# Three of a recurrent mixer's four projections by seven half products, with the sums on GpSimd

**Profile.** One profiled execution on the slowest core, in us unless ns is written; L12 is line 12 of the kernel. 1 busy time (PEld: TensorE's weight loads), 2 busy tenths in 40 slices (PEclk: granted clock), 3 DMA queues, 4 the chain that ended last, 5 costly groups with the idle time before them and its releaser, 6 DMA issues.

```text
span 1947.9 us, 22033 instructions
## 1 busy us (share of the span) xinstructions
PE 1905.6 (98%) x8622; PEld 992.4 (51%) x8622; DVE 796.5 (41%) x2049; ACT 432.1 (22%) x885; POOL 87.5 (4%) x116
## 2 busy tenths in 40 slices
PE   8999999999999899999999999999989999999999
PEld 6886644444444335544455444444433564564565
DVE  4643354222121143445636422212114538886663
ACT  2000111011111124166311111111102532214553
POOL 0000000000000010022100000000002000000000
PEclk9999999999999999999999999999999999999999
DMA  9805689999999993220478999999999431120000
GB/s 359 189 27 230 245 342 406 428 426 428 427 428 428 423 362 130 82 86 1 183 289 333 408 427 426 428 428 427 428 423 360 159 131 44 44 87 1 12 12 23
DMA packets 49703, 512.24 MB, mean 263 GB/s; under 512 B 5424, under 2 KB 7600, under 8 KB 19760
## 3 DMA queue, kind: packets, MB, share of 16 engines
q1 hardware_dynamic: 41136, 480.77, 60.5%
q0 software_dynamic: 8448, 29.89, 4.0%
HBM read 484.29 MB, written 26.35 MB: 262 GB/s over the span
## 4 chain that ended last, share of the span: by engine, by line
PE 89%; DMA 4%; DVE 3%; ACT 2%; issue 1%; POOL 1%; SPq 0%; DVEq 0%; ACTq 0%
PE ps L1135 21%; PE ps L1179 10%; PE ps L1102 8%; PE ps L545 6%; PE ps L2007 6%; PE ps L1552 6%; PE ps L756 5%; DMA ring<-in_wexp 4%; PE ps L1720 4%; PE ps L2341 3%; PE ps L1751 2%; PE ps L2381 2%; PE ps L2198 1%; PE ps L1204 1%; PE ps L2362 1%; PE ps L2403 1%
## 5 line engine op out<-in xcount | busy, mean ns | idle before, releaser
L1135 PE MATMUL ps<-ring,arena 128*48 128x512 f32 x1472 | 386.5, 601 | 13.3 <-issue 12.5
L1148 DVE TENSOR_TENSOR arena<-arena,ps 48x512 f32<-48x512 f32 x64 | 44.1, 690 | 423.1 <-ACT arena L1142 422.9
L1135 PEld LDWEIGHTS ps<-ring,arena 128*48 128x48 f32 x1472 | 111.1, 124 | 207.8 <-issue 206.0
L1135 PE MATMUL ps<-arena 128*48 128x512 f32 x576 | 183.8, 594 | 0.9 <-issue 0.9
L1102 PEld LDWEIGHTS ps<-arena,h 128*128 128x128 f32 x1024 | 158.8, 190 | 46.2 <-issue 46.2
L1179 PE MATMUL ps<-ring,arena 128*48 128x512 f32 x768 | 173.4, 593 | 4.4 <-DMA ring<-in_wexp 3.2
L1102 PE MATMUL ps<-arena,h 128*128 128x192 f32 (+1 forms) x1024 | 174.8, 325 | 0.0
L1142 ACT ACTIVATE arena<-ps 48x512 f32<-48x512 f32 x64 | 37.8, 590 | 440.6 <-PE ps L1135 440.6
L2007 PE MATMUL ps<-ring,arena 128*128 128x512 f32 (+3 forms) x384 | 132.7, 500 | 0.8 <-DVE arena L383 0.8
L756 PE MATMUL ps<-ring,arena 128*128 128x512 f32 x256 | 112.8, 595 | 0.1
L1552 PE MATMUL ps<-ring,arena 128*128 128x512 f32 x256 | 112.1, 593 | 0.0
(11 more groups left out here) (307 smaller groups left out, 2291.2 us busy)
## 6 DMA issues: line engine op xcount, KB each, us to landing
ring<-in_wexp SPq DMA_DIRECT2D x134, 2048.0 KB, 19.7
arena<-in_wexp SPq DMA_DIRECT2D x52, 2048.0 KB, 16.6
ring<-in_wall SPq DMA_DIRECT2D x25, 2048.0 KB, 11.8
ring<-in_wexp SPq DMA_DIRECT2D x12, 1024.0 KB, 14.7
y_d<-arena POOLq DMA_DIRECT2D x60, 192.0 KB, 7.1
yo_d<-arena SPq DMA_DIRECT2D x2, 4032.0 KB, 56.6
ring<-in_wall SPq DMA_DIRECT2D x3, 1536.0 KB, 7.2
xs_d<-h POOLq DMA_DIRECT2D x8, 512.0 KB, 9.4
```

The source lines that it names most:

```text
L1135: mm = pe.matmul(outs[m], xeT[:, e_ // 4 % 2, k, e_ % 4 * CAP:(e_ % 4 + 1) * CAP], ws[m][:, k, :], start=(k == 0), stop=(k == KT - 1))
L1148: dve.tensor_tensor(hh[0:CAP, e_ % 2, :], sl[0:CAP, e_ % 2, :], banks[1][64:64 + CAP, :], ALU.mult).then_inc(S["hh"], 1)
```

**Timings so far.**

- median of 3 runs: 1955.05 us (1953.64 to 1956.87)
- the profiled execution: 1949.75 us, of which the span 1947.9
- TensorE matmul busy: 1905.6 us, 98% of the span
- VectorE busy: 796.5 us, 41%
- ScalarE busy: 432.1 us, 22%
- GpSimd busy: 87.5 us, 4%
- the second mixer, from its first product to the output projection: 777.2 to 945.1 us

**Task.**

```python
def rglru_mixer(xn, w_in, conv_w, conv_bias, w_rg, b_rg, w_ig, b_ig, lam, w_out):
    y_branch, u = jnp.split(xn @ w_in, 2, axis=-1)
    y_branch = jax.nn.gelu(y_branch)
    u = depthwise_conv(u, conv_w, (2, 1)) + conv_bias
    ...
    h = (rglru_direction(uh, w_rg[0], b_rg[0], w_ig[0], b_ig[0], lam[0], False)
         + rglru_direction(uh, w_rg[1], b_rg[1], w_ig[1], b_ig[1], lam[1], True))
    return (y_branch * h) @ w_out
```

**Modification.** Three of the four projections (u = 1, 2, 3 in the new code) become seven half products. A half product is 2 column blocks x 4 contraction blocks of 128x128, by 256 tokens: 8 matmuls of 256 columns into one bank; eight of them would be a plain projection. With the weight quarters A11, A12, A21, A22 and the input quarters X11 to X22, GpSimd forms S1 = A21 + A22, S2 = S1 - A11, A11 - A21 in place of A21, and A12 - S2 in place of A12 (this fourth one after product 3 has read A12), each 128x1024; once for all three it forms T1, T2, T4 and one more in place of X12. ScalarE copies product 1 into P1, and VectorE forms the four output quarters from P1 and the other products with seven additions of 128x512 (`dve_added`). For unit 1 they go to `up4`, from which the convolution reads; for units 2 and 3 into `yT`, where ScalarE's gelu works in place.

The order changes as well. The half products run as 1, 3, 2, 5, 4, 7, 6. Product 1 of unit 2 + d stands behind gate block c = 5 in place of a column block behind c = 3, the other six behind the gates. On ScalarE the gelus wait for VectorE's additions. On VectorE the last half has its additions between the scans, and the products with y, which stood behind each scan, stand behind all four. A planned slot `b_sums` (no load) holds the sums of units 2 and 3, so unit 3 goes to the slot of unit 1.

```diff
-            plan(("b", q), W[next(wat)], UNIT, ("b_mm", 4 * q + 4))
+            plan(("b", q), W[next(wat)], UNIT, ("b_mm", 4 + 7 * q))
...
+        plan("b_sums", None, UNIT, ("b_mm", 25), ("a_rd", 35 + 21))
...
+        def pe_fast(pe, u, r):
...
+            if r == 7:
+                pe.wait_ge(S["a_rd"], B_ADDED[u, "C11"])
+                pe.wait_ge(S["a_sum"], B_SUM[u, 4])
...
+            for c in range(2):
+                for k in range(4):
+                    mm = pe.matmul(b_bank(u, r)[:, c, :], a[:, k, c * P:(c + 1) * P], x[:, k, :], start=(k == 0), stop=(k == 3))
+            mm.then_inc(S["b_mm"], 1)
...
+        def dve_added(dve, u, z):
...
+            name, r, out = {"C11": ("P1", 3, y[:, 0:2, LO]), "U2": ("P1", 2, kept["U2"]), "V": ("U2", 5, kept["V"]), "U3": ("U2", 4, kept["U3"]),
+                            "C22": ("U3", 5, y[:, 2:4, HI]), "C12": ("V", 7, y[:, 0:2, HI]), "C21": ("U3", 6, y[:, 2:4, LO])}[z]
...
+            dve.tensor_tensor(out, kept[name], b_bank(u, r), ALU.add).then_inc(S["a_rd"], 1)
...
+            pool.tensor_tensor(S1, A21, A22, ALU.add).then_inc(S["a_sum"], 1)
+            pool.wait_ge(S["a_sum"], B_SUM[u, 1])
+            pool.tensor_tensor(S2, S1, A11, ALU.subtract).then_inc(S["a_sum"], 1)
+            pool.tensor_tensor(A21, A11, A21, ALU.subtract).then_inc(S["a_sum"], 1)
...
# TensorE, in each direction
-                    if c == 3:
-                        pe_project(pe, 2 + d, 0, 1)
-                pe_project(pe, 2 + d, 1)
+                    if c == 5:
+                        pe_fast(pe, 2 + d, 1)
+                for r in B_ORDER[1:]:
+                    pe_fast(pe, 2 + d, r)
...
# ScalarE
-                for c4 in range(4):
-                    c = 4 * d + c4
-                    act.wait_ge(S["b_mm"], 8 + c + 1)
-                    act.activation(yT[:, c, :], banks[c % 4][:], ACT.Gelu_apprx_tanh).then_inc(S["by"], 1)
+                y = b_out(2 + d)
+                for z, blocks, toks, n in (("C12", slice(0, 2), slice(0, 512), 2), ("C22", slice(2, 4), HI, 0), ("C21", slice(2, 4), LO, 2)):
+                    act.wait_ge(S["a_rd"], B_ADDED[2 + d, z])
+                    o = act.activation(y[:, blocks, toks], y[:, blocks, toks], ACT.Gelu_apprx_tanh)
...
# VectorE, in the last half of each direction
+                    if hf == 1:
+                        dve_added(dve, 2 + d, "C11")
+                        dve_added(dve, 2 + d, "U2")
...
+                        if hf == 1 and cc == 2:
+                            dve_added(dve, 2 + d, "V")
+                        if hf == 1 and cc == 3:
+                            dve_added(dve, 2 + d, "U3")
+                            dve_added(dve, 2 + d, "C22")
...
-                            st.wait()
-                            product(c)
+                    if hf == 1:
+                        dve_added(dve, 2 + d, "C12")
+                    if d == 1 and hf == 1:
+                        st.wait()
+                        product(4)
+                        product(5)
+                    if hf == 1:
+                        dve_added(dve, 2 + d, "C21")
+                    if d == 1 and hf == 1:
+                        product(6)
+                        product(7)
...
# GpSimd
-            for k in range(12):
+            pool_weight_sums(pool, 1)
+            pool_token_sums(pool)
+            pool_last_sum(pool, 1)
+            pool_weight_sums(pool, 2)
+            for k in range(8):
+                gated(k)
+            pool_last_sum(pool, 2)
+            pool_weight_sums(pool, 3)
+            for k in range(8, 12):
                 gated(k)
...
+            pool_last_sum(pool, 3)
```

More of the change, by code:

```diff
@@ L1704, in build @@
         bI = [ar(18432, 4, 512), scr[:, 2048:4096].rearrange("p (k s) -> p k s", k=4)]
+        B_ORDER = (1, 3, 2, 5, 4, 7, 6)
+        B_SUM = {("T", 1): 28, ("T", 2): 29, ("T", 4): 30, ("T", 3): 31}
+        B_SUM.update({(u, z): 24 + n for u, ns in ((1, (1, 2, 3, 8)), (2, (9, 10, 11, 12)), (3, (13, 14, 15, 16))) for z, n in zip((1, 2, 3, 4), ns)})
+        B_ADDED = {(u, z): 35 + 7 * (u - 1) + n + 1 for u in (1, 2, 3) for n, z in enumerate(("C11", "U2", "V", "U3", "C22", "C12", "C21"))}
+        b_T = arena[:, AR:AR + 3072].rearrange("p (z k s) -> p z k s", z=3, k=4)
@@ new lines, in build, with b_at, b_bank, b_sums @@
+        up4 = ar(12288, 4, 516)
+        def b_at(u, r):
+            return 4 + 7 * (u - 1) + B_ORDER.index(r) + 1
+        def b_bank(u, r):
+            return banks[4 if (u, r) == (3, 6) else (b_at(u, r) - 5) % 4][:].rearrange("p (c s) -> p c s", c=2)
+        def b_sums(u):
+            room = ar(4096, 4096) if u == 1 else units["b_sums"].ap
+            S1, S2 = (room[:, 1024 * z:1024 * z + 1024].rearrange("p (k n) -> p k n", k=4) for z in range(2))
+            P1, U2, V, U3 = (room[:, 2048 + 512 * z:2560 + 512 * z].rearrange("p (c s) -> p c s", c=2) for z in range(4))
+            return S1, S2, dict(P1=P1, U2=U2, V=V, U3=U3)
@@ new lines, in pool_weight_sums @@
+        def pool_weight_sums(pool, u):
+            w = w8(("b", u))
+            A11, A21, A22 = w[:, 0:4, LO], w[:, 0:4, HI], w[:, 4:8, HI]
+            S1, S2, _ = b_sums(u)
+            pe_unit(pool, ("b", u))
+            if u == 1:
+                pool.wait_ge(*M("tmm", 0, 8))
+            if u == 2:
+                for name, v in units["b_sums"].before:
+                    pool.wait_ge(S[name], v)
+            if u == 3:
+                pool.wait_ge(S["b_mm"], b_at(2, 5))
+            pool.tensor_tensor(S1, A21, A22, ALU.add).then_inc(S["a_sum"], 1)
+            pool.wait_ge(S["a_sum"], B_SUM[u, 1])
+            pool.tensor_tensor(S2, S1, A11, ALU.subtract).then_inc(S["a_sum"], 1)
+            pool.tensor_tensor(A21, A11, A21, ALU.subtract).then_inc(S["a_sum"], 1)
@@ L1708, in sp_mixer_b @@
                 sp_load(sp, key)
[L1710 to L1721, removed]
         def pe_mixer_b(pe):
@@ L1737, in pe_mixer_b @@
             pe.wait_ge(*M("pl_t", 0, 8))
-            pe_project(pe, 0, 2)
-            pe_project(pe, 1)
+            for c4 in range(2, 4):
+                for k in range(KT):
+                    mm = pe.matmul(banks[c4][:], w[:, k, c4 * P:(c4 + 1) * P], xT[:, k, :], start=(k == 0), stop=(k == KT - 1))
+                mm.then_inc(S["b_mm"], 1)
+            for r in B_ORDER:
+                pe_fast(pe, 1, r)
             for d in range(2):
@@ L1752, in pe_mixer_b @@
                         mm.then_inc(S["b_gm"], 1)
-                    if c == 3:
-                        pe_project(pe, 2 + d, 0, 1)
-                pe_project(pe, 2 + d, 1)
+                    if c == 5:
+                        pe_fast(pe, 2 + d, 1)
+                for r in B_ORDER[1:]:
+                    pe_fast(pe, 2 + d, r)
         def act_mixer_b(act):
-            for c in range(8):
+            for c in range(4):
                 act.wait_ge(S["b_mm"], c + 1)
@@ L1806, in dve_mixer_b @@
             dve.memset(ar(22528, 1032), 0.0).then_inc(S["set"], 1)
+            for at in (0, 514):
+                st.did(dve.memset(up4[:, :, at:at + 2], 0.0))
             for c in range(8):
-                j = c % 2
-                dve.wait_ge(S["bu"], c + 1)
-                st.did(dve.tensor_scalar(uc[:, c, :], up[:, j, 0:512], cb[:, c, 0:1], cs("cbias")[:, c:c + 1], ALU.mult, ALU.add))
+                src = up[:, c % 2, :] if c < 4 else up4[:, c - 4, :]
+                if c < 4:
+                    dve.wait_ge(S["bu"], c + 1)
+                if c == 4:
+                    for z in ("C11", "U2", "V", "U3", "C22", "C12"):
+                        dve_added(dve, 1, z)
+                    dve.wait_ge(S["a_rd"], B_ADDED[1, "C12"])
+                if c == 6:
+                    dve_added(dve, 1, "C21")
+                    dve.wait_ge(S["a_rd"], B_ADDED[1, "C21"])
+                st.did(dve.tensor_scalar(uc[:, c, :], src[:, 0:512], cb[:, c, 0:1], cs("cbias")[:, c:c + 1], ALU.mult, ALU.add))
                 for m in range(1, 4):
                     st.wait()
-                    o = dve.scalar_tensor_tensor(uc[:, c, :], up[:, j, m:m + 512], cb[:, c, m:m + 1], uc[:, c, :], ALU.mult, ALU.add)
+                    o = dve.scalar_tensor_tensor(uc[:, c, :], src[:, m:m + 512], cb[:, c, m:m + 1], uc[:, c, :], ALU.mult, ALU.add)
                     if m < 3:
@@ L1832, in dve_mixer_b @@
                         dve.scalar_tensor_tensor(bT[:, cc, :], x1, 1.0, bT[:, cc, :], ALU.add, ALU.mult).then_inc(S["b_tM"], 1)
+                    if hf == 1:
+                        dve_added(dve, 2 + d, "C11")
+                        dve_added(dve, 2 + d, "U2")
+                    if d == 0 and hf == 0:
+                        dve.wait_ge(S["uct"], 8)
                     for cc in range(4):
```

63 lines of the change are left out of this document (60 added, 3 removed).

**Effect.** The kernel now needs 0.85% more time.

The changed kernel takes 1969.76 us (median of 4 runs, 1969.23 to 1971.01), the kernel before beside it 1954.84 (4 runs, 1953.64 to 1956.87): ratio 1.0085, 95% interval 1.0071 to 1.0099. It is slower by 14.9 us; the forecast was 20.5, with a range of 1959 to 1983.

The account below looks back on a forecast made before the run. The prediction took TensorE, busy 98%, to bound the mixer, with two other chains under a microsecond behind. Its terms, -9.9 + 5.4 + 6.7 + 0.5 + 13.6 + 4.2 = +20.5 us on a median of 1955.05, gave 1975 us, range 1959 to 1983.

Parts of the forecast that it names:

- Fewer columns, -9.9: TensorE's three projections: seven half products instead of a plain projection save 3.3 us each, -9.9 us.
- The gate groups, +5.4: Gate groups after the odd half product: TensorE waits 2.7 us for a sigmoid, once per direction, +5.4 us.
- GpSimd's sums: 128x1024 sums on GpSimd: 2.45 us each, holding VectorE some 2.2 us each time; PSUM additions not held.
- First of the three, 0: First shortened projection: its sums come early and the convolution has slack, cost 0 (up to 2.5 us).
- The second projection, +6.7 and 0.5: Second direction: sums delay VectorE's additions; TensorE waits 6.7 us for the fifth gate group, 0.5 for product 7.
- The end, +13.6: Mixer's end: product 4 ready 35.0 us after the last gate group, TensorE waits 14.3, less 0.7 before: +13.6.
- the wait in front of product 7: Last projection, part of the end's wait: about 4 us because product 7 needs GpSimd's fourth sum.
- The clock, +4.2: TensorE's clock halves behind the 6.7 us gap and before the output projection, +4.2 us; 2.7 us gaps harmless.
- the loads: Weight and expert loads: third projection's weights load about 24 us later, expert layer shifts as a whole, 0.
- The first: Rival: GpSimd and VectorE disturb each other little; +6 us, 1961 us, chance 0.14.
- The second: Rival: VectorE's tail is not what releases the output projection; -4.5 us, 1950.6 us, chance 0.07.
- the third: Rival: additions are held too and three or four gaps drop the clock; +27 us, 1982 us, chance 0.07.

Follow-up runs that it names:

- experiment 7: Kernel before with only the first of the three projections in seven half products, its fourth token sum in its own room: 1950.33 us, ratio 0.9991.
- experiment 2: Changed kernel with half products 1 and 3 of the second and third projection behind gate block c = 3: 1966.62 us, ratio 1.0066.
- experiment 1: Changed kernel with GpSimd's weight sums cut to 128 elements a partition instead of 1024: mixer stretch 191.7 us, total 2108.08 not comparable.
- experiment 4: Changed kernel with three weight sums of the last projection moved from GpSimd to VectorE behind the convolution: 1964.19 us, ratio 1.0058.
- experiment 5: Changed kernel with three unread matmuls of 512 columns filling each 2.74 us gap: 1970.39 us, ratio 1.0084.
- experiment 8: The kernel before, unchanged, run and profiled once more: 1954.83 us.
- experiment 3: Changed kernel with contraction blocks 0 to 3 of both first output products ahead of blocks 4 to 7: 1963.43 us, ratio 1.0058.
- experiment 6: Changed kernel with the edits of experiment 2, experiment 3 and experiment 4 together: 1954.46 us, ratio 1.0005.

**Why the prediction was right, and where its sizes were off.**

*Fewer columns, -9.9.* Right: 24.18 for each projection, and experiment 7 shows the gain by itself.

*The gate groups, +5.4.* Right: two waits of 2.74 for the sigmoid, predicted from one difference (the bank is free 13.0 us after the end of group 7, TensorE is back after 10.3). Experiment 2 shows that the place of the odd half product causes them, and also that removing them alone brings 3.0 us of stretch, since VectorE is next. The idle time was right; that the first of the two also drops the clock was not foreseen (below).

*GpSimd's sums.* 2.35 to 2.41 alone, between the 2.45 taken and the estimate of 2.25 beside it; 2.56 to 3.26 beside VectorE; and the additions from PSUM were not held, as taken. The Trainium skill, page SBUF — State Buffer, in its part on the two separate sides, says that for a VectorE instruction with two SBUF inputs beside a GpSimd one that reads SBUF the shared pair of ports is locked for a whole instruction and the other fully blocks. The scan of 3.26 beside sums of 2.56 to 3.26 agrees.

*First of the three, 0.* Right: experiment 7 has no new wait there.

*The second projection, +6.7 and 0.5.* The mechanism was right (experiments 1 and 4 each remove it), the size was 5.14 and nothing. I counted 8 us of held time on VectorE; the rows in this window give 7.1 (2.05 for one square's product, 1.0 and 2.1 for two products, 2.0 for a scan).

*The end, +13.6.* The term that was furthest off: measured 10.9 of waits less 0.4. From VectorE's first square (940.69) to product 4 (963.4) it took 22.7 us where I had 23.5. The rest was ahead of it: the square starts 9.15 us after the last gate group, not 11.5. The 6.7 of before and the 2.45 counted for the fourth sum make these 9.15 (cutting that sum short in experiment 1 gave 1.9 of them back); the 0.7 of shifted gates and the 1.5 of longer alternation did not come. The reason I gave for the wait in front of product 7 was wrong as well. The fourth sum ended at 940.2, 5 us before TensorE was there; product 7 waited 1.22 for the addition C11 on VectorE (it runs from 946.00), behind eight squares and products, and not about 4 for GpSimd.

*The clock, +4.2.* Measured 6.0. I took the gaps of 2.7 us as harmless; behind the first one the clock fell, 1.77 us, and experiment 5 confirms it. Behind the two long waits 2.05 and 2.21 were within the 1.7 to 2.5 of the earlier trace rows. The 0.2 beside each wait, 1.0 in all, had no term.

*The sum.* On the stretch +18.3 against +20.5 forecast. The misses partly offset each other, and that is luck: 3.1 and 2.1 too much for the end and the second projection, 1.8 and 1.0 too little for the clock and beside the waits. Behind the stretch 0.2 us is left, so the loads moved nothing, as taken. The medians differ by 14.9. Of the 20.5 us between the two first spans 2.0 lay ahead of the mixer; against the second trace of before (experiment 8) the span of the changed kernel is 15.4 longer, since that execution reached its mixer 4.3 us later than the first. That such differences ahead of the mixer account for the 3.4 between stretch and medians is argued from these traces, not shown for the other runs.

*The rivals.* The first, that GpSimd and VectorE hardly disturb each other, falls with the scan of 3.26 and with experiments 1 and 4. The second, that VectorE's tail releases nothing, falls with the 9.66 us wait and experiment 3. Of the third, that more gaps drop the clock was true (three did), that additions are held was not.

**What to carry to other kernels.**

Before shortening the work of the engine that is busy 98%, write down for each of its waits by how many microseconds the other engine is early now: here 0.7 us at the gates and less than nothing at the end, against 3.3 us taken away each time. The gain of 9.9 us was real, and nearly all of it came when the other engines' queues were put in the order in which TensorE asks for their results (1943.4 against 1969.8 us with the same arithmetic). Work handed to an idle engine is free only when its instructions don't fall beside those of an engine with which it takes turns.

**What the runs showed of the hardware that was not expected.**

- Whether a short gap drops TensorE's clock depends on more than its length. The same 2.74 us was followed by 8.64 us for 16 records in the first direction and by 6.94 in the second, in the changed kernel and in the traces of experiments 1, 3 and 4 alike; one of 2.07 (experiment 6) was followed by 8.64 too, one of 1.22 by nothing. What decides it stays open.
- A scalar operation of VectorE with one input from SBUF is held by GpSimd as well. On the changed kernel's VectorE, beside the token sum at 794.90 and later without one:

```profile
795.11 2.48 DVE L1931 TENSOR_SCALAR arena<-arena,cst 128x512 f32<-128x512 f32 x1 [1.73 <-ACT arena L1870]
...
801.90 0.54 DVE L1931 TENSOR_SCALAR arena<-arena,cst 128x512 f32<-128x512 f32 x1
```

The Trainium skill, page GPSIMD Engine Reference, section 8, names two kinds of VectorE instruction that contend, those with two SBUF inputs and those in a 2-port mode; this one has a single SBUF tensor as input and took 2.48 instead of 0.54; no run shows its mode. The additions that read one operand from PSUM kept 0.68.
